# Hybrid SSD and attention block: modulation sums folded by block transposes, four batched matmuls a stage, and unread matmuls in two passages

## The chip, the cores and the metric

One core of a Trainium2 chip runs one launch. The metric is the device time of that launch in microseconds. TensorE is PE here, VectorE DVE, ScalarE ACT, GpSimd POOL, and SP issues the DMAs of the weights.

## What is computed

One layer on 256 tokens of width 2048, fp32: a macaron half step with a SwiGLU feed-forward network (FFN), a mixer (SSD scan and sparse attention side by side, gated and merged), and a second half step with a SwiGLU FFN. Shift, scale and gate of each of the three steps come from a modulation vector of 9 x 2048 values, the product of a row `c` with a 2048 x 18432 matrix:

```python
mod = c_act @ w_ada[l] + b_ada[l]
sh1, sc1, g1, sh2, sc2, g2, sh3, sc3, g3 = jnp.split(mod, N_MOD, axis=-1)
hn = _modulate(_rms(h, norm_ffn1[l]), sh1, sc1)
h = h + 0.5 * g1[:, None, :] * _swiglu(hn, ffn1_w1[l], ffn1_w3[l], ffn1_w2[l])
hn = _modulate(_rms(h, norm_mix[l]), sh2, sc2)
h = h + g2[:, None, :] * _mixer(hn, ...)
hn = _modulate(_rms(h, norm_ffn2[l]), sh3, sc3)
h = h + 0.5 * g3[:, None, :] * _swiglu(hn, ffn2_w1[l], ffn2_w3[l], ffn2_w2[l])
```

## The kernel before

**Units.** All large products are cut into 850 units. A unit is a weight piece of 256 rows x 512 columns (512 KB). SP loads it into a ring of four (`raw`), ACT rounds it to `w_hi` (L724), DVE forms the rest `w_lo` = `raw` - `w_hi` (L1134, the unit's split), and PE multiplies hi x hi, hi x lo and lo x hi (L1798 to L1800: 12 matmuls of 512 columns a unit; L2022 to L2024: 24 of 256 columns in the blocks of the mixer that are wanted with the features on the partitions). Each ring has four places, so ACT's cast of unit n waits for PE to finish unit n - 4, and the load of unit n for the split of unit n - 4. Every engine works through its program in order.

**Stages.** FFN 1 (264 units: a peeled part, four trips of a loop with 48 units, eight last units), the mixer (input blocks, SSD groups, index scores and attention heads woven in between units), the merge (a loop of three trips of 40 units and a tail of eight units), FFN 2 (as FFN 1).

**Modulation.** The vector is made in 18 sets of 1024 columns; the first four are made ahead of FFN 1 and stay as they are. For the other 14, DVE multiplies 16 row pieces of 128 x 1024 by one value of `c` for each partition and adds them up in `ada_acc` (`ada_add`, L1158 and L1161). That leaves, for each column, 128 partial sums on the 128 partitions. PE adds these over the partitions: `sum_ada` (L1805) is eight fp32 matmuls, each with 128 columns of `ada_acc` as weights and one column of ones moving. DVE adds the bias (`mod_out`, L1168), which waits for PE, and the next set's first `ada_add` waits for the sum as well. Sets 4 and 5 are made in FFN 1's peeled part, one set in each of its trips, three in the mixer, one in each trip of the merge, and sets 16 and 17 in FFN 2's peeled part.

**Passages.** At the end of a stage PE turns the gate row (`turn_gate`), waits for DVE's product (`prod`, L1330) and turns that (`turn_act`, L1786), waits for ACT's copy and DVE's `act_lo`, and runs the last eight units. The gate row goes out and back through memory by two DMAs of POOL's queue, the second spreading it over the partitions (`gate`, L663 and L665), and DVE multiplies with it in `finish` (L1432). There DVE adds each quarter to the residual `h`, in order q = 0 to 3. PE turns the quarters of `h` between the last units and behind them (`turn_tail`, `turn_h`), ACT takes squares, DVE sums them (L1222), POOL makes `rstd` (L641, L644), PE spreads it (L1912), ACT copies it (L798), POOL normalises (L658), ACT and DVE make `xT_hi` and `xT_lo` (L815, L1284), and PE opens the next stage. In the merge `turn_merged` and `merged_lo` stand for `turn_act` and `act_lo`.

Of the kernel before, what the change touches and what calls it, by code (L numbers as in the profile page):

```python
# [55 lines left out]
ADA_PEELED = 2  # L56
TRIPS = (FBLK - 3) // 2
# [52 lines left out]
def build(nc, x, c, positions, w_ada, b_ada, norm_ffn1, ffn1_w1, ffn1_w3, ffn1_w2, norm_mix, w_in,  # L110
# [52 lines left out]
    dta = place("dta", region(HALF * SSD_H * 4), [HALF, SSD_H])  # L163
    sp_v = place("sp_v", region(HALF * SSD_H * 4), [HALF, SSD_H])
# [14 lines left out]
    row_inv = place("row_inv", region(16), [2, HALF])  # L179
    at_temp = (base[0] + P - 1) // P * P  # L180
# [71 lines left out]
    part_summed = sem("part_summed")  # L252
    part_ready = sem("part_ready")
# [263 lines left out]
    mixed_ada_end = [FRONT_END + 4 * UPB * i + 2 * UPB + 4 for i in range(ADA_MIXED)]  # L517
    ADA_SUM_AT = 2 * UPB + 4
# [106 lines left out]
    def _(pool):  # L625
# [9 lines left out]
                                pattern=[[1, P]], channel_multiplier=-1).then_inc(consts, 1)  # L635

# [55 lines left out]
    def _(act):  # L692
# [146 lines left out]
        def ffn(f):  # L839
# [205 lines left out]
        def mixer():  # L1045
# [65 lines left out]
            cast_units(MEND + SPLIT - 1)  # L1111
            gate_copy(1)
            merged_hi(At(QB - 1))
# [14 lines left out]
    def _(dve):  # L1128
# [13 lines left out]
        def ada_acc_of(e):  # L1142

            if e.per == 0 and (e.n0 < ADA_FIRST + ADA_PEELED or e.n0 >= ADA_FFN2):
                return ada_acc[e.n0 % 2], True
            return ada_acc[0], False

        def ada_add(m, k):

            slot, landed, _ = ada_slot(m)  # L1150
            e = At(m.n0 // KT, m.per // KT, m.trip)
            acc, two = ada_acc_of(e)
            dve.wait_ge(ada_in[slot], landed * 16)
            src = ada_row(slot)
            if k == 0:
                if e.n0 >= (2 if two else 1):
                    dve.wait_ge(ada_summed, e.count(plus=-1 if two and e.n0 > ADA_FIRST else 0))
# [101 lines left out]
        def ada_mixed():  # L1259

            while mixed[0] < done[0]:
                if mixed_ada(mixed[0]):
                    e, k = mixed_ada(mixed[0])
                    ada_add(At(e * KT + k), k)
                mixed[0] += 1
# [88 lines left out]
        def ffn(f):  # L1354
# [46 lines left out]
            mod_out(At((ADA_FIRST, ADA_FFN2)[f]), 6, ADA_PEELED)  # L1401
            with dve.Fori(0, TRIPS) as trip:
# [4 lines left out]
                if f == 0:  # L1407
                    mod_out(piece, 6)
# [3 lines left out]
            sub_units(n.n0 + 1)  # L1412
            if f == 0:
# [281 lines left out]
        def mixer():  # L1695
            for n in range(MIX, M1):
                sub_units(n + 1)
                ada_mixed()
                if n - 1 in mixed_ada_end:
                    mod_out(At(ADA_MIX + mixed_ada_end.index(n - 1)), 7)  # L1700
# [49 lines left out]
            with dve.Fori(0, QB - 1) as trip:  # L1750
                m = At(M1, MBODY, trip)
                for u in range(MBODY):
# [4 lines left out]
                    if u == MBODY - 2:  # L1757
                        mod_out(At(ADA_MERGE, 1, trip), 7)
# [11 lines left out]
            merge_att(At(MEND), At(QB - 1))  # L1770
            merged_lo(At(QB - 1))
# [12 lines left out]
    def _(pe):  # L1784
# [116 lines left out]

        def turn_tail(f, u):
# [432 lines left out]
```

## Time and profile before

| | |
|---|---|
| runs | 2644.47, 2646.6, 2647.0 us (median 2646.6) |
| profiled execution | 2646.27 us, of it the span 2644.5 us |
| PE busy | 2561.9 us, 97% of the span |
| DVE busy | 1813.5 us, 69% |
| ACT busy | 1148.9 us, 43% |
| POOL busy | 66.3 us, 3% |
| mean granted PE clock | 0.987 of full speed |
| DMA | 609.90 MB, mean 231 GB/s |

The span is what the profile shows, from the first to the last instruction; the time is 1.8 us longer. Busy time is the union of an engine's instructions. A matmul's record is longer than the distance to the next one, since matmuls overlap, so distances between starts are what counts for PE.

### The profile page before, as it was taken

How to read it: one execution, taken by the hardware profiler on the slowest of the kernel's cores; microseconds unless marked ns; L12 is line 12 of the kernel's file. 1: busy time of each engine (PE TensorE's matmuls, PEld its weight loads, DVE VectorE, ACT ScalarE, POOL GpSimd, SP SyncE). 2: the span in 40 equal slices, each digit the busy share in tenths (PEclk: the TensorE clock that was granted, in tenths of full speed). 3: DMA queues.
4: the chain of work that ended last, by engine and by line, in shares of the span. 5: the costliest groups of instructions: out<-in, count | busy, mean ns of one | idle time of the engine just before them, and what ended most of it. 6: DMA issues, size and time to landing. Idle time of an engine off the chain costs nothing.

```text
span 2644.5 us, 35005 instructions
## 1 busy us (share of the span) xinstructions
PE 2561.9 (97%) x12660; PEld 2162.5 (82%) x12660; DVE 1813.5 (69%) x2085; ACT 1148.9 (43%) x1403; POOL 66.3 (3%) x67
## 2 busy tenths in 40 slices
PE   6999999999997999999999999999899999999998
PEld 5788888888886999898788888887688888888886
DVE  6887767676765877966876676766669555555555
ACT  3343434344444555554455443443444344444442
POOL 1000000000001000000000000000200000000000
PEclk9899999999998999999999999999899999999999
DMA  9997878787875777754454687787489666666664
GB/s 372 340 362 270 284 223 278 228 275 231 266 235 184 245 256 260 256 160 129 125 167 134 201 288 244 263 270 227 149 295 341 183 191 191 190 191 190 190 190 151
DMA packets 292523, 609.90 MB, mean 231 GB/s; under 512 B 23682, under 2 KB 32452, under 8 KB 291524
## 3 DMA queue, kind: packets, MB, share of 16 engines
q1 hardware_dynamic: 290192, 600.78, 70.0%
q10 hardware_dynamic: 1700, 4.58, 0.5%
q0 software_dynamic: 528, 3.17, 0.3%
q8 instruction: 64, 1.05, 0.2%
q14 instruction: 39, 0.32, 0.0%
HBM read 604.24 MB, written 4.22 MB: 230 GB/s over the span
## 4 chain that ended last, share of the span: by engine, by line
PE 89%; DVE 6%; DMA 2%; issue 2%; ACT 1%; POOL 0%; SPq 0%; DVEq 0%; ACTq 0%; POOLq 0%
PE psum L1798 25%; PE psum L1800 25%; PE psum L1799 25%; PE psum L2022 3%; PE psum L2023 3%; PE psum L2024 3%; PE psum L2045 3%; PE psum L1786 2%; DMA ada_raw<-in_w_ada 1%; DVE w_lo L1134 1%; DVE ada_acc L1243 1%; PE psum L1805 1%; ACT w_hi L724 1%; DVE y L1432 0%; DMA ada_more<-in_w_ada 0%
## 5 line engine op out<-in xcount | busy, mean ns | idle before, releaser
L1134 DVE TENSOR_TENSOR w_lo<-raw,w_hi 128x1024 fp32r<-128x1024 f32 x850 | 1036.4, 1222 | 588.0 <-ACT w_hi L724 585.6
L724 ACT ACTIVATE w_hi<-raw 128x1024 fp32r<-128x1024 f32 x850 | 897.9, 1060 | 1042.6 <-PE psum L1800 957.0
L1798 PE MATMUL psum<-w_hi,xT_hi 128*128 128x512 f32 x1984 | 789.2, 398 | 8.9 <-issue 6.3
L1800 PE MATMUL psum<-w_hi,xT_lo 128*128 128x512 f32 x1984 | 776.9, 392 | 0.0
L1799 PE MATMUL psum<-w_lo,xT_hi 128*128 128x512 f32 x1984 | 776.4, 391 | 0.0
L1798 PEld LDWEIGHTS psum<-w_hi,xT_hi 128*128 128x128 f32 x1984 | 375.3, 189 | 90.2 <-issue 11.4
L1800 PEld LDWEIGHTS psum<-w_hi,xT_lo 128*128 128x128 f32 x1984 | 374.7, 189 | 79.7
L1799 PEld LDWEIGHTS psum<-w_lo,xT_hi 128*128 128x128 f32 x1984 | 375.2, 189 | 76.1
L1798 PE MATMUL psum<-w_hi,aT_hi 128*128 128x512 f32 x704 | 276.5, 393 | 5.7 <-DVE aT_lo L1336 5.0
L1799 PE MATMUL psum<-w_lo,aT_hi 128*128 128x512 f32 x704 | 275.7, 392 | 0.0
L1800 PE MATMUL psum<-w_hi,aT_lo 128*128 128x512 f32 x704 | 275.6, 391 | 0.0
L1161 DVE SCALAR_TENSOR_TENSOR ada_acc<-ada_raw,cact,ada_acc 128x1024 f32<-128x1024 f32 x210 | 269.3, 1282 | 0.1
L2022 PE MATMUL psum<-xT_hi,w_hi 128*128 128x256 f32 x640 | 183.6, 287 | 8.2 <-DVE xT_lo L1284 4.4
L2023 PE MATMUL psum<-xT_lo,w_hi 128*128 128x256 f32 x640 | 181.6, 284 | 0.0
L2024 PE MATMUL psum<-xT_hi,w_lo 128*128 128x256 f32 x640 | 181.6, 284 | 0.0
L1798 PEld LDWEIGHTS psum<-w_hi,aT_hi 128*128 128x128 f32 x704 | 133.3, 189 | 34.7 <-DVE aT_lo L1336 5.5
L1350 DVE TENSOR_TENSOR y<-psum,y 128x512 f32<-128x512 f32 x202 | 129.7, 683 | 42.2 <-PE psum L1800 42.2
L1800 PEld LDWEIGHTS psum<-w_hi,aT_lo 128*128 128x128 f32 x704 | 133.2, 189 | 27.9
L1799 PEld LDWEIGHTS psum<-w_lo,aT_hi 128*128 128x128 f32 x704 | 133.2, 189 | 27.7
L2022 PEld LDWEIGHTS psum<-xT_hi,w_hi 128*128 128x128 f32 x640 | 123.3, 193 | 9.3 <-DVE xT_lo L1284 5.2
L2023 PEld LDWEIGHTS psum<-xT_lo,w_hi 128*128 128x128 f32 x640 | 123.3, 193 | 0.0
L2024 PEld LDWEIGHTS psum<-xT_hi,w_lo 128*128 128x128 f32 x640 | 123.2, 193 | 0.0
(238 smaller groups left out, 1918.7 us busy)
## 6 DMA issues: line engine op xcount, KB each, us to landing
raw<-in_ffn_w SPq DMA_DIRECT2D x528, 512.0 KB, 4.3
ada_raw<-in_w_ada SPq DMA_DIRECT2D x248, 512.0 KB, 5.9
raw<-in_w_in SPq DMA_DIRECT2D x224, 512.0 KB, 3.7
raw<-in_w_br_ssd SPq DMA_DIRECT2D x32, 512.0 KB, 5.3
raw<-in_w_br_att SPq DMA_DIRECT2D x32, 512.0 KB, 4.6
raw<-in_w_out SPq DMA_DIRECT2D x32, 512.0 KB, 5.1
ada_more<-in_w_ada SPq DMA_DIRECT2D x24, 512.0 KB, 11.4
ada_raw<-in_w_ada SPq DMA_DIRECT2D x16, 256.0 KB, 7.9
```

The source lines that it names most:

```text
L724: nc.scalar.activation(w_hi[:, n.slot(SPLIT), 0:size], raw[:, n.slot(RAW), 0:size], ACT.Copy).then_inc(hi_ready, 1)
L1134: nc.vector.tensor_tensor(w_lo[:, n.slot(SPLIT), 0:size], raw[:, n.slot(RAW), 0:size], w_hi[:, n.slot(SPLIT), 0:size], ALU.subtract).then_ ...
L1161: nc.vector.scalar_tensor_tensor(out=acc[:], in0=src, scalar=cact[:, k:k + 1], in1=acc[:], op0=ALU.mult, op1=ALU.add).then_inc(ada_used, 1)
L1350: ins = nc.vector.tensor_tensor(y[:, s, q * NB:(q + 1) * NB], psum[:, bank + s, :], y[:, s, q * NB:(q + 1) * NB], ALU.add)
L1786: return nc.tensor.transpose(dst, src, ident[0:rows_, 0:rows_])
L1798: nc.tensor.matmul(o, hi[:, kt + k, toks], whi, start=a, stop=False)
L1799: nc.tensor.matmul(o, hi[:, kt + k, toks], wlo, start=False, stop=False)
L1800: ins = nc.tensor.matmul(o, lo[:, kt + k, toks], whi, start=False, stop=b)
L2022: nc.tensor.matmul(o, w_hi[:, s, cols], xT_hi[:, kt + k, :], start=a, stop=False, skip_group_check=True)
L2023: nc.tensor.matmul(o, w_hi[:, s, cols], xT_lo[:, kt + k, :], start=False, stop=False, skip_group_check=True)
L2024: ins = nc.tensor.matmul(o, w_lo[:, s, cols], xT_hi[:, kt + k, :], start=False, stop=b, skip_group_check=True)
L2045: return nc.tensor.matmul(o, a, b, start=first, stop=last)
```

## The change

The sum over partitions is taken apart. For each set DVE now works on `ada_acc` in four pieces of 256 columns: a transpose, which turns each block of 32 x 32 by itself, and a reduce over 32 neighbours, so that of 128 partial sums of a column four are left (one for each band of 32 partitions). They go to `fold_s`, 32 values a partition and set. At the end of a stage PE sums the sets of that stage together, with four fp32 matmuls against a constant pattern `fold_w` (`sum_folds`), and DVE adds the bias once (`mods_out`). `sum_ada`, `mod_out`, the second accumulator's use and PE's waits for them go. The gate, which depends on the last of the sets, is turned and copied behind the product instead of ahead of it. And `turn_tail`, in the passages from FFN 1 to the mixer and from the merge to FFN 2, gets 14, 9 and 14 matmuls of 512 columns into PSUM bank 3 that nobody reads (`busy`).

```diff
+FOLD = 32
+FOLD_COLS = 256
...
+        nc.gpsimd.memset(fold_w[:], 0.0).then_inc(fold_w_ready, 1)
+        for g in range(P // FOLD):
+            pool.wait_ge(fold_w_ready, g + 1)
+            nc.gpsimd.affine_select(out=fold_w[:, 3 * FOLD:4 * FOLD], in_=fold_w[:, 3 * FOLD:4 * FOLD],
+                                    compare_op=ALU.not_equal, fill=1.0, base=FOLD * g,
+                                    pattern=[[1, FOLD]], channel_multiplier=-1).then_inc(fold_w_ready, 1)
...
             cast_units(n0 + FFN_UNITS - UPB + 1)
+            act_hi(At(o0 + FBLK - 1))
             gate_copy(2 * f)
-            act_hi(At(o0 + FBLK - 1))
...
             cast_units(MEND + SPLIT - 1)
+            merged_hi(At(QB - 1))
             gate_copy(1)
-            merged_hi(At(QB - 1))
...
-        def mod_out(e, bank, sets=1):
-
-            cols = span(e.count() * 8, 8 * sets)
-            dve.wait_ge(ada_summed, e.count(plus=sets))
-            nc.vector.tensor_tensor(modT[:, cols], psum[:, bank, 0:8 * sets], badaT[:, cols], ALU.add).then_inc(mod_ready, sets)
+        def fold(e):
+
+            parts = ADA_COLS // FOLD_COLS
+            blocks = FOLD_COLS // FOLD
...
+            dve.wait_ge(ada_used, At((e.n0 + 1) * KT, e.per * KT, e.trip).count())
+            for c in range(parts):
+                steps = At(2 * ((e.n0 - ADA_FIRST) * parts + c), 2 * e.per * parts, e.trip)
+                if steps.n0:
+                    dve.wait_ge(fold_step, steps.count())
+                nc.vector.transpose(fold_tmp[:], ada_acc[0][:, c * FOLD_COLS:(c + 1) * FOLD_COLS]).then_inc(fold_step, 1)
+                dve.wait_ge(fold_step, steps.count(plus=1))
+                dst = where[:, c * blocks:(c + 1) * blocks] if e.per == 0 else where[:, 0, c * blocks:(c + 1) * blocks]
+                nc.vector.tensor_reduce(dst, fold_tmp[:].rearrange("p (b r) -> p b r", r=FOLD), AX.X, ALU.add).then_inc(fold_step, 1)
+
+        def mods_out(i, bank):
+
+            e, last = BATCHES[i]
+            cols = slice(8 * e, 8 * last)
+            dve.wait_ge(fold_summed, i + 1)
+            nc.vector.tensor_tensor(modT[:, cols], psum[:, bank, 0:8 * (last - e)], badaT[:, cols],
+                                    ALU.add).then_inc(mod_ready, last - e)
...
                 ada_add(At(e * KT + k), k)
+                if k == KT - 1:
+                    fold(At(e))
...
+                    if ada and w0 + u == 2 * BLOCK - 3:
+                        fold(ada)
...
             prod(At(o0 + FBLK - 1), n)
             sub_units(n.n0 + 1)
+            mods_out(2 * f, 6)
...
-                    if u == MBODY - 2:
-                        mod_out(At(ADA_MERGE, 1, trip), 7)
+                    if u == 4 * UPB + 4:
+                        fold(At(ADA_MERGE, 1, trip))
...
             merge_att(At(MEND), At(QB - 1))
+            mods_out(1, 6)
...
-        def sum_ada(bank, acc=ada_acc[0], at=0):
-            for j in range(8):
-                ins = nc.tensor.matmul(psum[:, bank, at + j:at + j + 1], acc[:, j * P:(j + 1) * P], ones[:, 0:1],
-                                       start=True, stop=True)
-            ins.then_inc(ada_summed, 1)
+        def sum_folds(i, bank):
+
+            e, last = BATCHES[i]
+            n = last - e
+            pe.wait_ge(fold_w_ready, P // FOLD + 1)
+            pe.wait_ge(fold_step, 2 * (ADA_COLS // FOLD_COLS) * (last - ADA_FIRST))
+            for g in range(P // FOLD):
+                part = fold_s[:, 0:n, :].rearrange("p e (j g) -> p g (e j)", g=P // FOLD)[:, g, :]
+                ins = nc.tensor.matmul(psum[:, bank, 0:8 * n], fold_w[:, (3 - g) * FOLD:(3 - g) * FOLD + P], part,
+                                       start=g == 0, stop=g == P // FOLD - 1)
+            ins.then_inc(fold_summed, 1)
...
+        def busy(f, count):
+
+            tile = aT_hi[:, 0:2, :] if f == 1 else oT_hi[:, KT // 2:KT // 2 + 2, :]
+            for _ in range(count):
+                nc.tensor.matmul(psum[:, 3, :], tile[:, 0, 0:P], tile.rearrange("p k t -> p (k t)"), start=True, stop=True)
+
         def turn_tail(f, u):
...
             if u == UPB:
                 for j in range(5, UPB):
+                    if j == UPB - 2:
+                        busy(f, 14)
                     turn_h(f, j)
 
+                busy(f, 9)
                 pe.wait_ge(rstd_ready, f + 1)
...
                 ins.then_inc(row_ready, 1)
+                busy(f, 14)
...
             n = At(n0 + FFN_UNITS - UPB)
+            pe.wait_ge(y_added, Y_ADDS[f] + (FBLK - 1) * QB)
+            sum_folds(2 * f, 6)
             pe.wait_ge(silu_ready, o0 + FBLK)
+            turn_act(At(o0 + FBLK - 1))
             pe.wait_ge(mod_ready, (ADA_MIX, N_ADA)[f])
             turn_gate((2, 8)[f])
-            turn_act(At(o0 + FBLK - 1))
...
             free_pair(0, At(NW // 2 + 2 * QB))
+            pe.wait_ge(y_added, Y_MIX + (QB - 1) * QB)
+            sum_folds(1, 6)
+            turn_merged(At(QB - 1), At(Y_MIX + (QB - 1) * QB))
             pe.wait_ge(mod_ready, ADA_FFN2)
             turn_gate(5)
-            turn_merged(At(QB - 1), At(Y_MIX + (QB - 1) * QB))
```

Left out are the places where PE called `sum_ada` and waited for `mod_ready`, and the buffers and semaphores.

## Rows read from the trace of the kernel before

**Rows 1.** The page, chain that ended last, shares by engine.

```profile
PE 89%; DVE 6%; DMA 2%; issue 2%; ACT 1%; POOL 0%; SPq 0%; DVEq 0%; ACTq 0%; POOLq 0%
```

**Rows 2.** Stretches: length, busy time (instructions) by engine, clock, DMA share, GB/s.

```profile
150.00:802.00 652.00, 652.00 (x2965) 542.38 (x2965) 457.47 (x448) 265.66 (x272) 0.00 (x0) 1.00 0.79 260
...
1902.00:2606.00 704.00, 704.00 (x3164) 584.49 (x3163) 421.41 (x415) 292.48 (x303) 8.52 (x5) 1.00 0.68 212
sum 2228.00, PE 2228.00 PEld 1892.97 DVE 1500.81 ACT 976.86 POOL 20.82; mean PE 557.00 PEld 473.24 DVE 375.20 ACT 244.21 POOL 5.20
```

**Rows 3.** Timeline of PE in FFN 1: start, length, what [idle before it, releaser].

```profile
240.47 0.39 PE L1798 MATMUL psum<-w_hi,xT_hi 128*128 128x512 f32 x1
...
251.35 1.84 PE L1805 MATMUL psum<-ones,ada_acc 128*128 128x1 f32 x16
...
258.63 1.84 PE L1805 MATMUL psum<-ones,ada_acc 128*128 128x1 f32 x16
```

**Rows 4.** One line's instructions, L1805: count, shortest, median, longest ns, first and last.

```profile
L1805 PE MATMUL psum<-ones,ada_acc x224: 164/250/251, 251.3 to 2071.8; 128*128 128x1 f32 x112
```

**Rows 5.** Line L1168, what DVE waited for before it: us in total, times.

```profile
  PE psum L1805: 27.7, 8
```

**Rows 6.** Groups of DVE: out<-in, shapes, count | busy us, mean ns | idle before.

```profile
L1462 DVE SCALAR_TENSOR_TENSOR conv<-padded,convT,conv 128x256 f32<-128x256 f32 x96 | 39.9, 477 | 0.0
...
L1655 DVE TENSOR_REDUCE row_max<-probs 128x2 f32<-128x512 f32 x16 | 11.0, 686 | 0.6
...
L1560 DVE TENSOR_SCALAR yg<-yg,y_rstd 128x256 f32<-128x256 f32 x16 | 4.9, 347 | 0.0
```

**Rows 7.** Timeline of DVE at set 4's last piece, in FFN 1's peeled part.

```profile
185.37 1.28 DVE L1161 SCALAR_TENSOR_TENSOR ada_acc<-ada_raw,cact,ada_acc 128x1024 f32<-128x1024 f32 x1
...
187.76 1.22 DVE L1134 TENSOR_TENSOR w_lo<-raw,w_hi 128x1024 fp32r<-128x1024 f32 x1
```

**Rows 8.** Timeline of PE, the first matmul of unit 39.

```profile
193.33 0.39 PE L1798 MATMUL psum<-w_hi,aT_hi 128*128 128x512 f32 x1
```

**Rows 9.** The chain that ended last, in order of time: start, us, what.

```profile
1120.85 2.62 PE psum L2045 x24
```

**Rows 10.** Timeline of PE at the end of FFN 1.

```profile
804.23 1.09 PE L1786 MATMUL psum<-ident,act_tok 128*128 128x128 f32 x8 [1.27 <-DVE act_tok L1330]
```

**Rows 11.** Stretches of the passages and of the tail, columns as in rows 2.

```profile
808.00:812.00 4.00, 4.00 (x12) 3.12 (x13) 3.17 (x3) 1.28 (x2) 0.00 (x0) 0.60 1.02 384
840.00:853.00 13.00, 5.85 (x24) 5.18 (x25) 7.01 (x8) 7.01 (x17) 7.27 (x5) 0.50 0.80 288
...
1884.00:1900.00 16.00, 8.30 (x24) 6.57 (x25) 9.98 (x12) 8.01 (x18) 9.38 (x6) 0.50 0.33 99
2612.00:2618.00 6.00, 5.99 (x14) 4.71 (x15) 3.36 (x3) 1.88 (x3) 0.00 (x0) 0.51 0.94 347
```

**Rows 12.** Timeline of PE, turns of h and spreading of rstd, in both passages.

```profile
840.96 1.97 PE L1786 MATMUL psum<-ident,h 128*128 128x128 f32 x8 [3.89 <-DVE h L1447]
...
1889.90 1.22 PE L1912 MATMUL psum<-ident,rstd 128*128 128x128 f32 x4 [2.43 <-POOL rstd L644]
```

**Rows 13.** Timeline of PE at the start of FFN 2, first and sixteenth matmul.

```profile
1894.89 0.76 PE L1798 MATMUL psum<-w_hi,xT_hi 128*128 128x512 f32 x1 [3.76 <-issue]
...
1901.26 0.40 PE L1798 MATMUL psum<-w_hi,xT_hi 128*128 128x512 f32 x1
```

**Rows 14.** Line L665, the DMA that spreads the gate: first and last start, time to landing.

```profile
L665 POOL DMA_DIRECT2D gate_ffn<-gate_rows x2: 553/558/562, 805.7 to 2609.7; - x2
L665 POOL DMA_DIRECT2D gate_mix<-gate_rows x1: 552/552/552, 1849.6 to 1849.6; - x1
...
DMA to landing us min/median/max: 6.9/7.1/10.3
```

**Rows 15.** Timeline of DVE, first use of the gate in the merge's end and in the tail.

```profile
1861.17 1.23 DVE L1432 SCALAR_TENSOR_TENSOR y<-gate_mix,y 128x1024 f32<-128x1024 f32 x1
...
2621.93 1.23 DVE L1432 SCALAR_TENSOR_TENSOR y<-gate_ffn,y 128x1024 f32<-128x1024 f32 x1
```

More of the change, by code:

```diff
@@ L163, in build @@
     dta = place("dta", region(HALF * SSD_H * 4), [HALF, SSD_H])
+    fold_s = place("fold_s", base[0], [6, ADA_COLS // FOLD])
     sp_v = place("sp_v", region(HALF * SSD_H * 4), [HALF, SSD_H])
@@ L179, in build @@
     row_inv = place("row_inv", region(16), [2, HALF])
+    fold_w = place("fold_w", region((P + 3 * FOLD) * 4), [P + 3 * FOLD])
+    fold_tmp = place("fold_tmp", region(FOLD_COLS * 4), [FOLD_COLS])
     at_temp = (base[0] + P - 1) // P * P
@@ L252, in build @@
     part_summed = sem("part_summed")
+    fold_w_ready = sem("fold_w_ready")
+    fold_step = sem("fold_step")
+    fold_summed = sem("fold_summed")
     part_ready = sem("part_ready")
@@ L515, in mixed_ada @@
         return (ADA_MIX + i, at.index(w)) if i < ADA_MIXED and w in at else None
-    mixed_ada_end = [FRONT_END + 4 * UPB * i + 2 * UPB + 4 for i in range(ADA_MIXED)]
-    ADA_SUM_AT = 2 * UPB + 4
+    BATCHES = ((ADA_FIRST, ADA_MIX), (ADA_MIX, ADA_FFN2), (ADA_FFN2, N_ADA))
     def turn_bank(f, j):
@@ L1140, in sub_units @@
                 done[0] += 1
[L1142 to L1146, printed above, removed]
         def ada_add(m, k):
             slot, landed, _ = ada_slot(m)
-            e = At(m.n0 // KT, m.per // KT, m.trip)
-            acc, two = ada_acc_of(e)
+            acc = ada_acc[0]
             dve.wait_ge(ada_in[slot], landed * 16)
@@ L1155, in ada_add @@
             if k == 0:
-                if e.n0 >= (2 if two else 1):
-                    dve.wait_ge(ada_summed, e.count(plus=-1 if two and e.n0 > ADA_FIRST else 0))
+                if m.n0 == ADA_FIRST * KT:
+                    dve.wait_ge(ada_summed, ADA_FIRST)
                 nc.vector.tensor_scalar(acc[:], src, cact[:, 0:1], None, ALU.mult).then_inc(ada_used, 1)
@@ L1162, in ada_add @@
                                                op0=ALU.mult, op1=ALU.add).then_inc(ada_used, 1)
-        def mod_out(e, bank, sets=1):
-            cols = span(e.count() * 8, 8 * sets)
-            dve.wait_ge(ada_summed, e.count(plus=sets))
-            nc.vector.tensor_tensor(modT[:, cols], psum[:, bank, 0:8 * sets], badaT[:, cols], ALU.add).then_inc(mod_ready, sets)
+        def fold(e):
+            parts = ADA_COLS // FOLD_COLS
+            blocks = FOLD_COLS // FOLD
+            i = max(i for i in range(3) if BATCHES[i][0] <= e.n0)
+            at = e + -BATCHES[i][0]
+            where = fold_s[:, at.n0, :] if e.per == 0 else fold_s[:, bass.ds(at.trip + at.n0, 1), :]
+            dve.wait_ge(ada_used, At((e.n0 + 1) * KT, e.per * KT, e.trip).count())
[13 more added lines that the diff above has]
+                                    ALU.add).then_inc(mod_ready, last - e)
         def set_summed(e):
@@ L1264, in ada_mixed @@
                     ada_add(At(e * KT + k), k)
+                    if k == KT - 1:
+                        fold(At(e))
                 mixed[0] += 1
@@ L1950, in second, with hidden @@
                         unit(n + (UPB + 2 * q + k), aT_hi, aT_lo, 2 * k, SECOND_BANKS[q], k == 0, k == 1)
-            def hidden(n, o, adds, mods=None, ada=None, after_second=False):
+            def hidden(n, o, adds, after_second=False):
                 pe.wait_ge(silu_ready, o.count(plus=1))
@@ L2089, in ssd_y @@
                 pe.wait_ge(y_gated, g)
-            if g == 2:
-                pe.wait_ge(mod_ready, ADA_MERGE)
             for k in range(4):
@@ L2197, in mixer @@
             for n in range(MIX, M0):
-                if n in mixed_ada_end:
-                    i = mixed_ada_end.index(n)
-                    pe.wait_ge(ada_used, (ADA_MIX + i + 1) * KT)
-                    if i == 2:
-                        pe.wait_ge(y_gated, 2)
-                    sum_ada(7)
                 for b in range(NW):
@@ L2252, in mixer @@
                     for u in range(UPB):
-                        if part * UPB + u == MBODY - 4:
-                            pe.wait_ge(ada_used, At((ADA_MERGE + 1) * KT, KT, trip).count())
-                            pe.wait_ge(y_added, At(Y_MIX + QB, QB, trip).count())
-                            sum_ada(7)
                         if part == 0 and u == 5:
```

22 lines of the change are left out of this document (2 added, 20 removed).

## Prediction

> **What bounds the kernel now.** I read the chain of work that ended last first. TensorE (PE) carries 89% of it, VectorE (DVE) 6% [rows 1]. So the question for every edit is whether it takes time from PE, or from DVE in the few places where DVE is last. The table of stretches answers it: in four stretches (150 to 802, 877 to 1237, 1333 to 1845 and 1902 to 2606), 2228 us together, PE is busy for the whole of the time, at full clock, while DVE is busy for two thirds [rows 2]. What leaves PE inside these stretches leaves the span, unless another engine then becomes late. Between them lie the start, the two passages (end of a stage, gate, residual, norm, first unit of the next stage, 802 to 877 and 1845 to 1902), a DVE-bound part of the mixer (1237 to 1333), and the tail.
>
> **Part 1: the fourteen sums leave PE.** Each modulation set of 1024 columns ended with `sum_ada`: eight fp32 matmuls of one moving column, 16 records. To price one, look at FFN 1 [rows 3]. Four units run from 240.47 to 251.35, so a unit takes 2.72 us. From the start of the first sum at 251.35 to that of the second at 258.63 lie 7.28 us with two units in them: 7.28 - 5.44 = 1.84 us for a sum, the slower restart of the matmul behind it included. The trace has 224 records of this line [rows 4], 14 sums, the first at 251 and the last at 2072: 6 in FFN 1, 3 in the mixer, 3 in the merge, 2 in FFN 2. All lie in the full stretches of [rows 2]. 14 x 1.84 = 25.8 us leaves the path. The DVE-bound part of the mixer holds no sum, and shifts as a whole.
>
> DVE also waited for these sums, in order, with its splits queued behind: 27.7 us in 8 waits [rows 5]. Those waits go.
>
> **Part 2: what replaces them on DVE.** One `fold` is four transposes and four reduces of 128x256, each waiting for the one before: 8 instructions, 14 folds. The trace has no transpose. Rows of the same width take 0.35 us (tensor_scalar) and 0.48 us (scalar_tensor_tensor); a reduce of 512 elements takes 0.69 us [rows 6]. The bounds for one are thus 0.35 and 0.69 us; I take 0.45, near the two rows of the same width. A fold is 8 x 0.45 = 3.6 us (2.8 to 5.5), all of them 50 us on an engine with some 830 us idle. What matters is where a fold falls: a unit's split (`w_lo`) queues behind it, and PE waits for splits. The tightest place is the first fold, in FFN 1's peeled part behind the k = 15 add at 185.37. The next split (unit 39, counting splits and groups of 12 matmuls from the first unit) is at 187.76 to 188.98, and PE opens that unit at 193.33 [rows 7, 8]: 4.3 us of lead, of which the fold takes 3.6. So the fold is hidden there with 0.7 us left. Elsewhere DVE has idle time behind each split, or the removed wait returned some 3 us. Cost taken: nothing, with up to 1.9 us for each of the four peeled folds if an instruction costs 0.69 us (4 x 1.2 us, 5 us). This dense part also runs with the DMA queues near full; the delay of a load is bounded by the same 3.6 us and by the same lead.
>
> **Part 3: three batched sums at the stages' ends.** `sum_folds` is four fp32 matmuls with up to 48 moving columns: 8 records. The nearest row is the 128x64 product of the mixer: 24 records in 2.62 us, 0.11 us each, so 0.9 us [rows 9]. They stand where PE waits for `prod`: 1.27 us idle at 804.23, plus the 0.27 us of the gate turn that moves behind [rows 10]. Hidden, with 0.6 us to spare. `mods_out` (0.17 us) goes between the product and `act_lo` on DVE, where DVE waits for ScalarE anyway. Cost: nothing.
>
> This is where a page speaks against the change. The row shows two records for each fp32 matmul. The Trainium skill, FP8 and Floating Point Precision, section Matmul Precision, has true FP32 as four passes through the array. By that a batched sum would be 16 steps of 0.11 us, 1.8 us, 0.3 us past the pause in each of three places, and the total 0.9 us later.
>
> **Part 4: unread matmuls in the passages.** First the clock. In the passages it is granted at half (1.2 GHz against 2.4) from 840 to 853 and from 1884 to 1900; at 840.96 PE had stood 3.89 us before the last turns of `h` [rows 11, 12]. Fourteen matmuls of 512 columns at 0.227 us (a unit of [rows 3] by 12) take 3.2 us and fill that wait, nine take 2.0 us of the 2.4 us before `rstd`, the last fourteen 3.2 us of the 3.8 us before the first unit. If the clock stays up:
> - The `rstd` matmuls are on the chain in both passages: 1.22 us for 4 records at half clock [rows 12]; at 2.4 GHz 4 x 0.11 plus one latency of 0.17, 0.6 us. Gain 0.6 us, twice.
> - FFN 2 starts on PE at 1894.89, and its first 15 matmuls reach to 1901.26: 0.425 us each instead of 0.227 [rows 13]. From there PE never waits, so 15 x 0.198 = 3.0 us is gained.
> - The mixer's first unit is slow too, but the next unit waits for VectorE's `xT_lo`, so nothing more there.
> Sum 1.2 + 3.0 = 4.2 us.
>
> The short pauses at the stages' ends get no filler in this change (only the 0.9 us of sum). The clock also fell behind them: in FFN 1 after 808, in the tail after 2612 [rows 11], and in the merge between. I leave them as they are.
>
> **Part 5: the gate moves back.** PE turns the gate after `turn_act`, ScalarE copies it after `act_hi`, and POOL's two DMAs follow: about 3.4 us later (the pause of 1.27 us, the turns of 1.09 us [rows 10] and ScalarE's two copies, some 1.1 us). In the merge ScalarE's reload of `h` moves by those copies too, 1.3 us. The second DMA needs 6.9 to 10.3 us to land [rows 14]. In the tail its issue moves from 2609.7 to about 2613.1, landing 2620.2; DVE wants it at 2621.93 [rows 15]. In the merge the issue moves from 1849.6 to about 1854, landing 1861 to 1864 by the two ends; DVE wants it at 1861.17 [rows 15], and PE has 1.3 us more before it turns that quarter of `h`. I take 0; the bound is 1.5 us, in the merge.
>
> **Sum.** The profiled execution took 2646.27 us (span 2644.5). Less 25.8 and 4.2 that is 2616.3 us; the median of the runs is 0.3 us above the profiled one, so 2616.5 us.
>
> **The rivals.**
> (a) The unread matmuls don't keep the clock up, or start at the lower one. For it: fourteen would take 6.0 us at 0.425 us each and delay the last turns by 2 us, nine would take 3.8 us and delay `rstd` by 1.5 us. Against it: PE is at full clock when it reaches them. The 4.2 us are lost and up to 3.5 us added in each passage: 2620 to 2628. Chance 0.12.
> (b) Folds longer than 0.45 us an instruction, or the DMA queues made late by them in the dense parts: 5 to 10 us given back, 2621 to 2627. Chance 0.10.
> (c) The clock also holds in the three pauses at the stages' ends. Some 34 matmuls run slow behind them now (14 of them in the 6 us of the tail's row), 0.2 us each: 6.7 us less, 2609.8. For it: 0.9 us of new work in each pause. Against: 2.5 us stay empty behind it. A partial form (one of three) is as likely as all. Chance 0.13, 2609 to 2613.
> (d) The sums' time isn't returned, since splits or loads are last as soon as PE is faster. Against it: the leads of 4.3 us and more. With half given back 2629. Chance 0.04.
> (e) Slower than before: one mechanism, the fold on DVE. With the lead of 4.3 us at every fold, a fold of F us costs PE F - 4.3 us, fourteen times. That uses up the 30 us gained at F = 6.4 us, 0.8 us an instruction, above the bound that a reduce of twice the width sets. At 1.0 us an instruction the time is 2616.5 + 14 x 3.7 = 2668 us. Chance 0.03.
> That the change does not do what it says (sums still at PE) is excluded by the diff.
>
> **How the numbers follow.** The forecast, 2613 to 2620 with the bounds of parts 2, 3 and 5, has 0.57. The range of 2610 to 2625 takes in most of (a), (b) and (c); above it lie (d), (e) and a part of (a) and (b), below it a part of (c), together under 2 in 10. A measurement of this kernel tells 0.2% (5.3 us) from no change. Faster by more: all but (e) and the edge of (d), 0.96; within 0.01; slower 0.03.
>
> **What would show it right or wrong.** Part 1: no line with one moving column after 150 us, units 2.72 us apart throughout, PE still full in the four stretches. Part 2: transposes and reduces at 0.35 to 0.5 us, no PE wait on `w_lo` in FFN 1's first 100 us after the peeled fold. Part 3: three groups of 8 records in about 0.9 us, ahead of the product's turns and not delaying them. Part 4: clock 1.0 from the `h` turns to the first unit in both passages, `rstd` matmuls at 0.6 us. Part 5: no DVE wait on the gate's DMA. Wrong it would be with PE idle before units at the folds, with the clock at 0.5 in a passage, or with DVE last at a gate.

## The result and the profile after

The changed kernel takes 2633.99 us (median of 5 runs, 2633.36 to 2634.67) against 2647.0 us before it: a ratio of 0.9952, 95% interval 0.9937 to 0.9966. It is 13 us faster where 30 were forecast. The direction was right; the time lies 9 us above the range. The profiled execution took 2633.74 us (span 2632.0).

The page, chain that ended last, answers to [rows 1]:

```profile
PE 88%; DVE 6%; DMA 2%; issue 2%; ACT 1%; POOL 0%; SPq 0%; DVEq 0%; ACTq 0%; POOLq 0%
```

The same stretches of the changed kernel, moved with its work, and two stretches in the passages and two behind stage ends; columns as in [rows 2] and [rows 11]:

```profile
150.00:793.00 643.00, 643.00 (x2853) 529.06 (x2852) 474.71 (x490) 263.96 (x270) 0.00 (x0) 1.00 0.78 262
...
1888.00:2592.00 704.00, 704.00 (x3122) 579.61 (x3121) 429.16 (x432) 294.23 (x306) 10.92 (x6) 1.00 0.65 213
840.00:853.00 13.00, 10.50 (x68) 9.75 (x67) 10.70 (x12) 6.25 (x12) 6.79 (x4) 0.87 0.77 275
1870.00:1890.00 20.00, 17.45 (x82) 13.74 (x81) 13.26 (x15) 12.40 (x27) 10.41 (x7) 1.00 0.33 105
1837.00:1844.00 7.00, 5.00 (x12) 3.94 (x13) 2.51 (x4) 1.70 (x4) 0.61 (x1) 0.51 0.88 335
2598.00:2605.50 7.50, 5.90 (x15) 4.66 (x16) 4.69 (x5) 3.52 (x6) 1.17 (x2) 0.54 0.69 221
```

PE is as full as before, at full clock, and the sums are gone from it. Yet the stretches did not shrink by what the sums took. Take the 704 us of FFN 2, with 3,164 matmul records before. Two sums leave (32 records, 3.7 us), and in the time they free 16 more matmuls of 0.227 us should fit: 3,148. It is 3,122. The 26 that are missing are 5.9 us, so each matmul must take longer, or some must. The page's groups show which:

```profile
L1827 PE MATMUL psum<-w_hi,xT_hi 128*128 128x512 f32 x1984 | 788.0, 397 | 5.9 <-issue 3.1
L1827 PE MATMUL psum<-w_hi,aT_hi 128*128 128x512 f32 x704 | 280.3, 398 | 4.8 <-DVE aT_lo L1366 4.3
```

The kernel before has these groups at its line 1798:

```profile
L1798 PE MATMUL psum<-w_hi,xT_hi 128*128 128x512 f32 x1984 | 789.2, 398 | 8.9 <-issue 6.3
L1798 PE MATMUL psum<-w_hi,aT_hi 128*128 128x512 f32 x704 | 276.5, 393 | 5.7 <-DVE aT_lo L1336 5.0
```

Each of these matmuls has `w_hi` or `w_lo` as its moving operand and a second operand as its stationary one (its weights): `xT`, which holds the normalised input, or one of the working buffers `aT` (product of the FFN), `yT` and `oT` (outputs of scan and attention) and `mT` (merged rows). With `xT` as the stationary operand nothing has changed, with `aT` one matmul is 5 ns longer. The timeline of PE shows it at a unit: here is the changed kernel's unit 39, which answers to [rows 8], and the start of unit 40, which has `xT`.

```profile
191.00 0.40 PE L1827 MATMUL psum<-w_hi,aT_hi 128*128 128x512 f32 x1
...
193.80 0.40 PE L1827 MATMUL psum<-w_hi,xT_hi 128*128 128x512 f32 x1
```

It is 2.80 us for a unit that took 2.72 before. Over the whole trace the mean distance between starts of 512-column matmuls was 227 ns before, for every operand. It is 232.5 ns now for `aT`, `yT`, `oT` and `mT`, and still 227 for `xT` (for `aT` 226.8 ns before and 232.4 now). There are 3 x 704 + 9 x 128 = 3,264 of the slow ones, so 3264 x 5.6 ns = 18.3 us. Half of the 2,112 with `aT` lie in FFN 2: 1056 x 5.6 ns are the 5.9 us that were missing there.

Against the kernel before, the starts of the units give the whole account. By unit 16, at 126 us, the changed kernel is 2.8 us ahead (faster start). The fourteen sums are worth 25.8 us. The slow matmuls take back 18.3 us. The first passage gives 0.5 us, the second 3.3, and the gate in the merge costs 1.5. That makes -12.6 us; the last unit starts 12.5 us earlier (2634.51 and 2622.04).

What the prediction listed as steps, in the changed kernel. VectorE's fold behind set 4's last piece answers to [rows 7]:

```profile
183.94 0.45 DVE L1183 STREAM_TRANSPOSE fold_tmp<-ada_acc 128x256 f32<-128x256 f32 x1
184.42 0.42 DVE L1186 TENSOR_REDUCE fold_s<-fold_tmp 128x8 f32<-128x256 f32 x1
...
187.22 0.42 DVE L1186 TENSOR_REDUCE fold_s<-fold_tmp 128x8 f32<-128x256 f32 x1
187.56 1.28 DVE L1380 TENSOR_TENSOR y<-psum,y 128x512 f32<-128x512 f32 x2
188.76 2.35 DVE L1148 TENSOR_TENSOR w_lo<-raw,w_hi 128x1024 fp32r<-128x1024 f32 x2
```

PE at the end of FFN 1 ([rows 10]), in the first passage and in the second ([rows 12, 13]):

```profile
794.73 1.01 PE L1840 MATMUL psum<-fold_s,fold_w 128*128 128x48 f32 x8
796.36 1.06 PE L1815 MATMUL psum<-ident,act_tok 128*128 128x128 f32 x8 [0.62 <-DVE act_tok L1360]
...
828.92 3.44 PE L1941 MATMUL psum<-aT_hi 128*128 128x512 f32 x14
...
837.47 0.71 PE L1956 MATMUL psum<-ident,rstd 128*128 128x128 f32 x4 [1.24 <-POOL rstd L658]
...
1878.57 0.71 PE L1956 MATMUL psum<-ident,rstd 128*128 128x128 f32 x4 [1.25 <-POOL rstd L658]
1879.04 3.45 PE L1941 MATMUL psum<-oT_hi 128*128 128x512 f32 x14
1883.10 0.47 PE L1827 MATMUL psum<-w_hi,xT_hi 128*128 128x512 f32 x1 [0.62 <-issue]
```

VectorE at the gates, answering to [rows 15]:

```profile
1850.61 1.23 DVE L1462 SCALAR_TENSOR_TENSOR y<-gate_mix,y 128x1024 f32<-128x1024 f32 x1 [2.16 <-DMA gate_mix<-gate_rows]
...
2609.41 1.22 DVE L1462 SCALAR_TENSOR_TENSOR y<-gate_ffn,y 128x1024 f32<-128x1024 f32 x1
```

### The profile page after: what moved, and what is told of

Its sections match the earlier page's. It is cut to its first block, busy times and chain, and to the rows that moved or that the text cites. A ratio compares the mean times of both kernels' runs of the same rounds, so it can differ in the third digit from the quotient of the medians.

```text
span 2632.0 us, 34896 instructions
## 1 busy us (share of the span) xinstructions
PE 2568.1 (98%) x12534; PEld 2152.3 (82%) x12534; DVE 1858.9 (71%) x2188; ACT 1148.6 (44%) x1403; POOL 68.6 (3%) x72
## 4 chain that ended last, share of the span: by engine, by line
PE 88%; DVE 6%; DMA 2%; issue 2%; ACT 1%; POOL 0%; SPq 0%; DVEq 0%; ACTq 0%; POOLq 0%
PE psum L1827 25%; PE psum L1829 25%; PE psum L1828 25%; PE psum L2057 3%; PE psum L2058 3%; PE psum L2059 3%; PE psum L2080 2%; PE psum L1815 2%; DVE ada_acc L1269 1%; DMA ada_raw<-in_w_ada 1%; DVE w_lo L1148 1%; ACT w_hi L738 1%; DVE y L1462 1%; DVE h L1465 0%; PE psum L1915 0%
## 5 line engine op out<-in xcount | busy, mean ns | idle before, releaser
L1168 DVE SCALAR_TENSOR_TENSOR ada_acc<-ada_raw,cact,ada_acc 128x1024 f32<-128x1024 f32 x210 | 269.9, 1285 | 0.1
```

Of the source, the lines that this page charges most:

```text
L1168: nc.vector.scalar_tensor_tensor(out=acc[:], in0=src, scalar=cact[:, k:k + 1], in1=acc[:], op0=ALU.mult, op1=ALU.add).then_inc(ada_used, 1)
```

## The experiments

The runs came in groups, and each group had its own runs of the kernel before, whose median lay between 2645.9 and 2647.9 us. A ratio is taken against those of its group. Differences of 1 or 2 us between runs of different groups tell nothing.

**Where a buffer lies.** The theory after this reading: the new `fold_w` (896 bytes) and `fold_tmp` (1,024 bytes) are placed ahead of the working buffers, and push `at_temp`, where `aT`, `yT`, `oT` and `mT` lie, up by 1,920 bytes. Counted from the first buffer, `at_temp` was a multiple of 256 and now is an odd multiple of 128, while `w_hi`, `w_lo` and `xT` stayed. The rival: the matmuls are slowed by something else that the change brought, such as VectorE's folds or TensorE's clock.

e1_pad_temp is the changed kernel with

```diff
-    at_temp = (base[0] + P - 1) // P * P
+    at_temp = (base[0] + 255) // 256 * 256
```

> The changed kernel with one more line of padding: the working buffers behind the new 1,920 bytes start at a multiple of 256 from the base instead of 128, so they stand 2,048 bytes behind their old place and not 1,920. Placement theory (in the changed kernel 3,264 matmuls whose stationary operand lies in the moved buffers start 232.5 ns apart instead of 227, those on xT stay at 227): the distance returns to 227 ns, 3,264 x 5.6 ns = 18 us less, some 17 of it on the path, so 2616 to 2617 us. Rival, the slow matmuls come from DVE's folds or from PE waiting less and reading against it: placement changes nothing, 2634 us and 232.5 ns.

Measured: 2618.01 us (2616.57 to 2620.69), ratio 0.9893 (0.9876 to 0.9909). 128 bytes of padding are worth 16 us. The slow matmuls gave back 18 us in the trace; some 2.6 us of the faster start are gone again, which the section on the start below takes up. The group of `aT` in its page:

```profile
L1827 PE MATMUL psum<-w_hi,aT_hi 128*128 128x512 f32 x704 | 276.8, 393 | 5.1 <-DVE aT_lo L1366 4.3
```

The next two ask the kernel before the same question. e2_before_shift_temp moves the working buffers alone:

```diff
-    at_temp = (base[0] + P - 1) // P * P
+    at_temp = (base[0] + P - 1) // P * P + P
```

> The kernel before, with its working buffers (aT, yT, oT, mT, ada_raw and the like) moved up by 128 bytes and nothing else. Placement theory: the matmuls with their stationary operand there go from 227 to 232.5 ns, 17 to 18 us more, 2664 us. Rival (folds or the new order slow them): 2647 us and 227 ns, as before.

Measured: 2660.05 us (2659.59 to 2661.34), ratio 1.005 (1.0033 to 1.0067). The distances are 232.5 ns for the same operands. So no part of the change itself is needed for the slow matmuls. The time is only 12 us longer and not 18.3, though.

e3_before_shift_all moves every buffer:

```diff
-    origin = (nc.sbuf_base + 63) // 64 * 64
+    origin = (nc.sbuf_base + 63) // 64 * 64 + P
```

> The kernel before, with every buffer moved up by 128 bytes, xT, w_hi and w_lo too, so that distances between buffers stay. If the absolute place of the stationary operand counts: every unit's matmuls go to 232.5 ns, 9,216 of 512 columns x 5.6 ns = 52 us more, about 2697 us. If only the place of the stationary relative to the moving operand (w_hi, w_lo) counts: 227 ns everywhere and 2647 us.

Measured: 2642.32 us (2641.24 to 2644.25), ratio 0.9982 (0.9973 to 0.9992). All matmuls are at 227 ns, so the absolute place of an operand is not what slows them:

```profile
L1798 PE MATMUL psum<-w_hi,aT_hi 128*128 128x512 f32 x704 | 276.5, 393 | 5.7 <-DVE aT_lo L1336 5.0
```

It is also 5.6 us faster than the kernel before, which neither theory had said; e2 is 6 us better than its 18.3 us. The rest of the placement runs sharpened the first point and then took up this second one.

e5_before_shift_from_w puts `base[0] += P` ahead of `w_hi` in the kernel before, e6_before_shift_from_xT the same line ahead of `xT_hi`. e7_before_temp_64 is e2 with `P // 2` for the added `P`.

> The kernel before, with 128 bytes put between the landing buffer raw and w_hi, so that w_hi, w_lo, the xT buffers and the working buffers all move by 128 bytes against raw and keep their distances to one another. If what counts is the distance between a matmul's stationary operand (xT, aT, yT, oT, mT) and its moving operand (w_hi, w_lo), every 512-column matmul still starts 227 ns after the one before it, and the time stays within some 6 us below or 1 us above the kernel before (2641 to 2649 us). If it is the distance of the stationary operand to the buffer where transfers land, all 9,216 of these matmuls take 232.5 ns, and the time is 9216 x 5.6 ns = 52 us longer, 2699 us.

> The kernel before, with 128 bytes put between w_lo and xT_hi: the xT buffers and the working buffers move by 128 bytes against w_hi and w_lo. By the theory of the distance between stationary and moving operand, all 9,216 matmuls of 512 columns (5,952 of them with xT, 3,264 with aT, yT, oT and mT) start 232.5 ns apart: +52 us, 2693 to 2699 us. If the step belongs to the working buffers alone (to how they lie against xT or against their own neighbours), nothing changes: 2641 to 2649 us. What the FFN's 256-column matmuls (now 120 ns apart, with w as the stationary operand) do is open.

> The kernel before, with the working buffers 64 bytes higher instead of 128. If the cost is there wherever the distance is not a multiple of 256 bytes, the 3,264 matmuls that read aT, yT, oT and mT take up to 232.5 ns, and the time is that of the 128-byte shift (2660 us). If it belongs to odd multiples of 128 bytes alone, they stay at 227 ns and the time is 2641 to 2649 us. A cost in between (229 to 231 ns, 2648 to 2656 us) would say that it grows with the distance.

Measured: e5 2641.78 us (ratio 0.9983, 0.9974 to 0.9993), every distance 227 ns. e6 2687.21 us (1.0157, 1.014 to 1.0173), every distance 232.2 to 232.6 ns, `xT` now too. The 256-column matmuls, with `w` as the stationary operand and `xT` as the moving one, are not slower in e6, though their two operands lie 128 bytes off as well: back to back they start 119.2 ns apart against 119.9 in e3 and e5. Against e5, which has the same fast start (below), e6 takes 45 us longer. The 9,216 matmuls at 5.2 to 5.6 ns make 49 us, less 1.3 us for the 1,920 of 256 columns; some of them lie where PE does not bound the time, in the start and in the part of the mixer that waits for VectorE. e7 2666.56 us (1.0079, 1.0062 to 1.0096), 233.1 to 233.6 ns for the working buffers, more than with 128 bytes; its 20.6 us are 3264 x 6.4 ns. The groups of e5, of e6 and then of e7:

```profile
L1799 PE MATMUL psum<-w_hi,aT_hi 128*128 128x512 f32 x704 | 276.5, 393 | 5.7 <-DVE aT_lo L1337 5.0
```

```profile
L1799 PE MATMUL psum<-w_hi,xT_hi 128*128 128x512 f32 x1984 | 798.5, 402 | 8.4 <-issue 6.3
L1799 PE MATMUL psum<-w_hi,aT_hi 128*128 128x512 f32 x704 | 280.8, 399 | 5.5 <-DVE aT_lo L1337 5.0
```

```profile
L1798 PE MATMUL psum<-w_hi,aT_hi 128*128 128x512 f32 x704 | 281.3, 400 | 5.5 <-DVE aT_lo L1336 5.0
```

What counts is thus the distance between the stationary operand (`xT`, `aT`, ...) and the moving one (`w_hi`, `w_lo`) in the partition. At the multiples of 256 bytes that were run a 512-column matmul starts 227 ns after the last, at 64 or 128 bytes off one 232.2 to 233.6 ns. Why the distance counts, no run shows. The landing buffer `raw` plays no part (e5). By the Trainium skill, SBUF — State Buffer, section A bandwidth-pool intuition that's wrong (but worth ruling out), weight loads have a second, independent read port beside the moving operand's. Taken to mean that the places of the two operands can't matter to each other, that would give e6 and e5 the same time; the measurement decides against this reading, by 45 us.

**The faster start.** Busy time from 20 to 80 us, columns as in [rows 2], first the kernel before, then the changed one, then e2 and e7:

```profile
20.00:80.00 60.00, 50.87 (x221) 39.05 (x222) 50.14 (x51) 25.39 (x32) 5.50 (x3) 0.94 1.06 384
```

```profile
20.00:80.00 60.00, 51.30 (x226) 40.95 (x227) 51.32 (x52) 25.90 (x33) 5.50 (x3) 0.91 1.04 401
```

```profile
20.00:80.00 60.00, 50.42 (x222) 39.24 (x222) 50.40 (x52) 25.17 (x32) 5.50 (x3) 0.94 1.05 404
```

```profile
20.00:80.00 60.00, 50.65 (x221) 39.02 (x221) 50.34 (x51) 25.19 (x32) 5.50 (x3) 0.94 1.06 384
```

The DMA share is full in all; the last number, GB/s, is not. It is 401 to 405 in every kernel whose working buffers (where the modulation weights land) begin at a multiple of 256 bytes of the partition itself (the changed kernel, e2, e3, e5, e6, e9 to e12), and 384 or 385 where they begin 128 or 64 bytes off one (the kernel before, whose first buffer begins at byte 16,512, and e1, e4, e7, e8). The start is bound by these loads. At unit 16 the nine kernels of the first kind are 2.7 to 4.0 us ahead of the kernel before, and the other four are between 0.5 us ahead and 2.5 behind, so this is worth some 4 us. By the Trainium skill, DMA: Bandwidth & Descriptors, section How a descriptor splits into AXI transactions, a descriptor that does not start at a multiple of 256 bytes begins its first transaction at the boundary below it and carries unused bytes. Nearly all bytes here come in packets of 2,048 bytes; 128 unused bytes would be 6% of one, an estimate from that page. In the traces such a packet takes 84.2 ns on average where the buffers begin at a multiple of 256 bytes and 88.7 ns where they don't, 5% more. In two points the traces differ from the rule. At 64 bytes above the place of the kernel before (e7) the unused bytes would be 192, or 9% by the same estimate; it moves 384 GB/s like the kernel before. And the rule should count for `raw` too: e2, with `raw` 128 bytes off, moves 404 GB/s, e3, with it aligned, 405. From 2200 to 2550 us, where only `raw` is loaded and the DMA queues are not full, 87% of these packets take 84 ns in the kernel before (`raw` 128 bytes off) as in e3. So the slower packets go with the place of the working buffers while the queues are full, and what makes them slower stays open.

e9_after_all_256 brings both effects together in the changed kernel:

```diff
-    origin = (nc.sbuf_base + 63) // 64 * 64
+    origin = (nc.sbuf_base + 255) // 256 * 256
...
-    h_base = place("h_base", region(32), [8])
-    h_rstd = place("h_rstd", region(32), [8])
+    h_base = place("h_base", -64, [8])
+    h_rstd = place("h_rstd", -32, [8])
...
-    at_temp = (base[0] + P - 1) // P * P
+    at_temp = (base[0] + 255) // 256 * 256
```

> The changed kernel with every large buffer at a multiple of 256 bytes of the partition, the working buffers among them (two small vectors moved into the gap ahead of the first buffer, so that it all fits). Theory: besides the distance between the two operands of a matmul, the place of the buffers into which the modulation weights land counts by itself. In the six profiles so far the first 130 us move 407 GB/s where the working buffers begin at a multiple of 256 bytes (the changed kernel, the shifts of the working buffers by 128 bytes) and 387 GB/s where they don't (the kernel before, the shift by 64, the changed kernel moved by 128), and TensorE's units past the start come 3.6 to 4.1 us earlier. Then this kernel has 227 ns between its 512-column matmuls and the fast start: 2618.0 - 3.8 = 2614 us (2612.5 to 2615.5). If the fast start is a chance of the order in which things land, it stays at 2617 to 2619 us.

Measured: 2614.24 us (2613.97 to 2617.36), ratio 0.9881 (0.9864 to 0.9897), 404 GB/s in the start. That is 3.8 us below e1, as expected; with each taken against the kernel before of its own group, 3.0 us (32.9 against 29.9 us gained).

**The unread matmuls alone.** e4_pad_no_busy is e1 without the three calls of `busy` in `turn_tail`.

> The padded kernel of e1_pad_temp without the unread matmuls of the passages (all 74 of them left out, nothing else). By the prediction they give 4.2 us: 2620.7 us against 2616.5, the clock at half for 13 us around each rstd, FFN 2's first 15 matmuls at 0.425 us and the rstd matmuls at 1.22 us. Rival: the clock comes back by itself or the first unit waits for VectorE anyway, and it makes under 1 us.

Measured: 2622.09 us (2621.39 to 2623.89), ratio 0.9906 (0.989 to 0.9923), 4.1 us above e1. Of these the passages hold about half. The two profiled executions differ by 5.4 us: 0.4 us arise in the first passage and 1.8 us in the second; 2.4 us are there by unit 40 already, in the start, where the two programs are the same. The rest, about 1 us, arises around the stage ends. By these two traces the unread matmuls are worth 2.2 us in the passages, where 4.2 were forecast. Its stretches in the passages, columns as in [rows 11]:

```profile
834.00:846.00 12.00, 5.79 (x25) 5.13 (x25) 6.45 (x8) 6.31 (x16) 7.27 (x5) 0.50 0.90 320
1867.00:1881.00 14.00, 6.31 (x20) 5.03 (x21) 7.98 (x11) 8.00 (x18) 7.39 (x6) 0.51 0.30 87
```

Without them the clock is at 0.50 in both passages, as before the change. But e4 also comes out of the second passage 1.5 us better than the kernel before: its half clock ends 2.9 us after FFN 2's first matmul, that of the kernel before 6.2 us after it (6.0 to 6.2 in all six kernels with the order of before). So the second passage's 3.3 us are not all owed to the unread matmuls. What in the rest of the change brings the clock back earlier was not tried.

**The gate.** e8_gate_first is e1 with the gate ahead of the last merged block on three engines:

```diff
@@ ScalarE
-            merged_hi(At(QB - 1))
             gate_copy(1)
+            merged_hi(At(QB - 1))
@@ VectorE: mods_out(1, 6) inside merge_att, ahead of its last add
-            mods_out(1, 6)
@@ TensorE
-            turn_merged(At(QB - 1), At(Y_MIX + (QB - 1) * QB))
             pe.wait_ge(mod_ready, ADA_FFN2)
             turn_gate(5)
+            turn_merged(At(QB - 1), At(Y_MIX + (QB - 1) * QB))
```

> The changed kernel with its working buffers moved by 128 bytes, as in the run before of that kind (2618.0 us), and the merge's gate sent ahead: VectorE adds the modulations between the two steps of the last merge, TensorE turns the gate before the merged block, and ScalarE copies it out before the block's casts. The gate's first transfer starts some 2.5 us earlier, so VectorE's wait of 2.16 us for it at the merge's end goes; the merged block comes 0.2 to 0.5 us later. If that wait cost the path 1.5 us as read from the trace, the time falls by 0.9 to 1.5 us (2616.5 to 2617.1 us), and the unit after it starts at the same distance from the kernel before as the one ahead of it. If the wait was covered by TensorE's own work, nothing is gained or 0.5 us is lost.

Measured: 2617.68 us (2616.83 to 2618.54), ratio 0.9894 (0.9878 to 0.9911), 0.3 us below e1, too little to tell. In the traces the wait was 2.98 us in e1 and is 0.48 here:

```profile
1841.16 1.23 DVE L1462 SCALAR_TENSOR_TENSOR y<-gate_mix,y 128x1024 f32<-128x1024 f32 x1 [0.48 <-DMA gate_mix<-gate_rows]
```

e8 reaches the merge's end 2.0 us behind e1 (1.7 us behind by unit 16 already), falls to 2.7 us behind there, as the merged block comes later, and leaves it 0.6 us behind. So the merge's end gives 1.4 us, and the later start hides them. e10_all_256_gate_first puts the same edit on e9.

> As the run before it, with the merge's gate sent ahead. The trace of the gate-first kernel shows 2.18 us less between the merge's last units and the FFN, of which the 1.74 us later start hid most. So 1.5 to 2.2 us below the run before it, near 2612 us. If that kernel's late start and its gain in the merge belong together, it is no faster than the run before it.

Measured: 2614.15 us (2613.79 to 2616.63), ratio 0.9879 (0.9863 to 0.9896): no gain. e9's own wait for this gate was only 0.86 us. What the gate's two transfers take varies with what else is in flight, so the reordering is worth between nothing and 1.4 us.

**The pauses at stage ends.** e11_fill_stage_ends adds to e10 a helper and four calls:

```diff
+        def hold(count):
+            for _ in range(count):
+                nc.tensor.matmul(psum[:, 7, 0:P], ident[:], ident[:], start=True, stop=True)
@@ end of an FFN: behind sum_folds, and behind turn_gate
+            hold(2)
+            hold(8)
@@ end of the merge: behind turn_gate(5), and behind turn_merged
+            hold(4)
+            hold(8)
```

> As the run before it, with 22 more unread matmuls of 128 columns (on the identity) in four pauses at stage ends: two behind the sums of an FFN, eight behind its gate's turn, four and eight around the turn of the last merged block. In the profiles so far each of these ends has 1.7 to 3.9 us of pause and is followed by 3.4 us (6.8 us in the merge and at the end) at a clock of 0.50. If unread work keeps the clock there as it does in the passages, the three ends give back 1.7, 3.4 and 3.4 us less what the matmuls themselves put in the way: 4 to 7 us, near 2606 us. If the clock falls all the same, as it does in the first passage, the time is 2612 to 2614 us.

Measured: 2613.38 us (2612.48 to 2615.11), ratio 0.9873 (0.9856 to 0.9889), 0.8 us below e10. The clock no longer falls at any of the three ends, and PE reaches unit 843, in the tail, 3.8 us earlier than in e10. Then VectorE waits:

```profile
2583.94 1.29 DVE L1380 TENSOR_TENSOR y<-psum,y 128x512 f32<-128x512 f32 x2 [2.42 <-PE psum L1830]
2589.67 1.22 DVE L1462 SCALAR_TENSOR_TENSOR y<-gate_ffn,y 128x1024 f32<-128x1024 f32 x1 [4.44 <-DMA gate_ffn<-gate_rows]
```

PE stands 4.09 us behind that, and the clock falls there instead. At FFN 1's end it is the same: PE goes from 0.6 us behind e10 to 1.9 us ahead, VectorE's wait for the gate is 2.76 us against 0.88, and two units later PE is level with e10. The merge's end gives 2.3 us that stay until the tail. e12_gates_first_filled sends the gates of the FFN ends ahead as well:

```diff
@@ VectorE
+            mods_out(2 * f, 6)
             sub_units(n.n0 + 1)
-            mods_out(2 * f, 6)
@@ ScalarE
+            gate_copy(2 * f)
             act_hi(At(o0 + FBLK - 1))
-            gate_copy(2 * f)
@@ TensorE
-            turn_act(At(o0 + FBLK - 1))
             pe.wait_ge(mod_ready, (ADA_MIX, N_ADA)[f])
             turn_gate((2, 8)[f])
+            turn_act(At(o0 + FBLK - 1))
```

> As the run before it (2613.4 us), with the gates of the two FFN ends sent ahead as the merge's is: VectorE adds the modulations right behind the last product and ahead of the next conversion, TensorE turns the gate ahead of the last block, ScalarE copies it ahead of that block's casts. In the run before it the filled pause at the last stage end started TensorE 3.8 us earlier, and VectorE then waited 4.44 us for the gate, so that nothing was left of it. If the wait for the gate is what ate the gain, the gate now lands some 1.8 us earlier and the kernel ends 1.5 to 2 us sooner: 2611.5 to 2612 us. If the end is set by VectorE's own steps behind the last matmuls, nothing changes: 2613 to 2614 us.

Measured: 2612.17 us (2611.04 to 2612.88), ratio 0.9872 (0.9855 to 0.9888). VectorE's wait for the gate in the tail is 2.67 us and the clock stays up from 150 us to the last units; the stretch of the tail, e11 and then e12:

```profile
2570.00:2606.00 36.00, 31.34 (x144) 25.63 (x143) 23.56 (x26) 8.31 (x10) 1.16 (x2) 0.91 0.36 117
```

```profile
2570.00:2606.00 36.00, 28.73 (x142) 23.24 (x140) 27.36 (x29) 8.43 (x10) 1.16 (x2) 1.00 0.36 132
```

e12 has the lowest time found, 22 us below the changed kernel and 34 us below the one before. The steps from e9 to e12 are 0.1, 0.8 and 1.2 us, each within what the runs can tell. The last one vanishes when e11 and e12 are taken against the kernel before of their own groups (33.7 us gained by both), so only the shorter wait is shown, and no gain in time.

## Why the prediction was wrong

**The step that failed** is the one behind the whole sum: that what leaves PE in the full stretches leaves the span, with "units 2.72 us apart throughout". Each instruction that the change adds or takes away was priced. The two new buffers in its first lines were not, and they move operands of matmuls that the change does not touch. That costs 18.3 us. The same move gives back some 3 us at the start, by the place where the modulation weights land, which the prediction did not have either. With both effects taken out, e1 measures 2618.0 us against the forecast of 2616.5. That it comes so near is in part luck: the unread matmuls gave less than forecast and another 1.5 us of the second passage came unforeseen.

**Part 1** holds. At units 156, 204 and 252 of e1, each behind one sum, the lead over the kernel before goes from 7.11 to 8.96 to 10.81 us: 1.85 us for a sum against 1.84. The waits of [rows 5] are gone.

**Part 2** holds. The transpose takes 0.445 us and the reduce 0.42, against 0.45 for either. The split of unit 39 is done at 190.0 at the latest, with the unit at 191.00: 1 us was left of the lead, 0.7 had been forecast, and PE does not wait. In e1 that unit starts 0.2 us late (2.96 us behind unit 38 instead of 2.72), and the unit ends 0.37 us later against the kernel before: there the last row piece landed later, and the fold's price of nothing was 0.4 us too low.

**Part 3** holds: 8 records in 1.01 us against 0.9, and PE still waits 0.62 us for the product. The rule of four passes in the Trainium skill, FP8 and Floating Point Precision, section Matmul Precision, would have given 1.8 us by the estimate in the prediction; each fp32 matmul has two records here, and the sum stayed inside its pause.

**Part 4** holds in its sum: 0.5 us in the first passage and 3.3 us in the second, against 0.6 and 3.6. The `rstd` matmuls take 0.71 us instead of 1.22, and FFN 2 starts at full clock. As a cause it holds only in part: e4 shows that 1.5 us of the second passage come without the unread matmuls, whose own share is 1.8 us there and 0.4 in the first passage. The clock also fell once behind the mixer's first unit, at 847.3 us (0.87 over the stretch), and the prediction had named a half clock in a passage as a sign of being wrong; PE waits for VectorE there anyway (1.88 us at 846.98).

**Part 5**: the cost was taken as 0 with a bound of 1.5 us in the merge. The bound is what happened: VectorE waits 2.16 us for the gate there, PE stands and the units behind it are 1.5 us later. In the tail there is no wait, as said. At FFN 1's end, which the prediction did not price, there is one of 0.26 us. So the sign "no DVE wait on the gate's DMA" spoke against the prediction.

**The rivals.** (a), (b), (d) and (e) are refuted: the clock was up at the unread matmuls, and in the changed kernel neither folds, splits nor loads were late (the 0.4 us in e1 is the most that one of them cost). (c) did not happen in the changed kernel, where the clock is at 0.51 and 0.54 behind the merge and in the tail, and falls at FFN 1's end too (799.5 us). When its condition was made true, in e11, PE gained 3.8 us of the 6.7, and most of that then went to the gate.

## What to carry to other kernels

Read a change's allocations like its instructions: a buffer put ahead of others moves them all, and where TensorE is full, 5.6 ns on each of 3,264 matmuls took back more than half of the gain here. When a kernel is bound by matmuls, look at the distance between their starts, by operand, before and after; a change of it that stops at one operand points to a place and not to work. Keep the stationary operand a multiple of 256 bytes away from the moving one, try the same for the start of the buffers where loads land while the DMA queues are full, and look at both again after each new buffer. Both are what was fastest in this kernel; few distances were tried, and the place of `raw` made no difference.

## What the runs showed that was not expected

- The distance between a matmul's two operands in the partition sets its pace. 512 fp32r columns start every 227 ns with the operands at a multiple of 256 bytes from each other, every 232.5 ns at 128 bytes off one, every 233.1 to 233.6 ns at 64 off one (e7). Other distances were not tried. Matmuls of 256 columns with the roles exchanged did not get slower at 128 bytes off (e6).
- Loads into working buffers at a multiple of 256 bytes ran at 401 to 405 GB/s, and at 384 to 385 GB/s at 64 or 128 bytes off one, in fourteen profiles of fourteen (20 to 80 us, queues full). A packet of 2,048 bytes took 84.2 and 88.7 ns.
- FFN 2 began at 1.2 GHz both in e4 and in the kernel before; the clock was back at 2.4 GHz after 2.9 us in e4 and after 6.2 us in the kernel before.
